# A decoder trunk on one core: merged attention matmuls, stick-breaking scores held in PSUM, even last projection chunks

## What was changed

`arg` no longer computes the scores again: it adds to what `z` left in PSUM, with three matmuls (384, 128 and 256 columns) in place of nine of 128. The fourth bank is kept for `z` and `arg`, so `z` of a head waits until `arg` of the head before is drained, and every other step turns through three banks. In the list `arg` now comes ahead of `sbT` and `z` of the same place. `z`, `out` and `sbo` take two matmuls in place of three, over the same columns. The indexer's heads are computed in pairs whose matmuls alternate between rows 0 to 63 and rows 64 to 127. The last two chunks, the first to be loaded, have 420 columns each instead of 512 and 328.

```diff
+LAST_W = (D_IN - (len(CHUNKS) - 2) * NW) // 2
+def first_col(n):
+    return n * NW if n < len(CHUNKS) - 1 else (len(CHUNKS) - 2) * NW + LAST_W
 def width(n):
-    return min(NW, D_IN - n * NW)
+    return NW if n < len(CHUNKS) - 2 else LAST_W
...
     for i in range(SB_HEADS + 2):
         a = []
+        if i >= 2:
+            a.append(("arg", i - 2))
         if i < SB_HEADS:
             a.append(("sbT", i))
         if 1 <= i <= SB_HEADS:
             a.append(("z", i - 1))
-        if i >= 2:
-            a.append(("arg", i - 2))
...
+TURNING = [s for s in FILLS if s[0] not in ("z", "arg")]
+TURN_AT = {s: n for n, s in enumerate(TURNING)}
+def held_by(step):
+    kind, h = step
+    if kind == "arg":
+        return []
+    if kind == "z":
+        return [("arg", h - 1)] if h else []
+    n = TURN_AT[step] - (BANKS - 1)
+    return [TURNING[n]] if n >= 0 else []
...
         def bank(step):
-            return pb[FILL_AT[step] % BANKS]
+            return pb[TURN_AT[step] % (BANKS - 1)] if step in TURN_AT else pb[BANKS - 1]
...
-                        f = FILL_AT[step]
-                        wait_drained(pe, l, *FILLS[max(f - BANKS, 0):max(f - BANKS + 1, 0)], *reads(kind, h))
+                        wait_drained(pe, l, *held_by(step), *reads(kind, h))
+                        if kind == "idx" and h % 2 == 0:
+                            wait_drained(pe, l, *held_by((kind, h + 1)))
...
                     elif kind == "idx":
-                        r = slice(IDX_DIM * (h % 2), IDX_DIM * (h % 2) + IDX_DIM)
-                        c = C_QI + (h // 2) * P
-                        mm(b[:, 0:P], pr[r, 0, c:c + P], dkv[r, 1, 0:P], start=True, stop=True)
-                        mm(b[:, P:TRI], pr[r, 1, c:c + P], dkv[r, 1, 0:SEQ], start=True, stop=True).then_inc(filled, 1)
+                        if h % 2 == 0:
+                            c = C_QI + (h // 2) * P
+                            for t, (at, end) in enumerate(((0, P), (P, TRI))):
+                                for side in range(2):
+                                    r = slice(IDX_DIM * side, IDX_DIM * (side + 1))
+                                    last = mm(bank((kind, h + side))[:, at:end], pr[r, t, c:c + P], dkv[r, 1, 0:end - at],
+                                              start=True, stop=True)
+                                    if t == 1:
+                                        last.then_inc(filled, 1)
...
                     elif kind == "out":
-                        mm(b[:, 0:P], dkv[:, h % 2, 2 * P:3 * P], dp[:, h % 2, 0:P], start=True, stop=True)
-                        mm(b[:, P:SEQ], dkv[:, h % 2, 2 * P:3 * P], dp[:, h % 2, P:SEQ], start=True, stop=False)
+                        mm(b[:, 0:SEQ], dkv[:, h % 2, 2 * P:3 * P], dp[:, h % 2, 0:SEQ], start=True, stop=False)
...
-                        for at, j, i in ((0, 0, 0), (P, 0, 1), (SEQ, 1, 1)):
-                            o = b[:, at:at + P]
-                            last = mm(o, cols(ck)[:, j, :], cols(cq)[:, i, :], start=True, stop=(kind != "arg"))
-                            if kind == "arg":
-                                mm(o, tab[:, T_SUM:T_SUM + P], sba[:, h, at:at + P], start=False, stop=False)
-                                if i == j:
-                                    last = mm(o, ident, tab[:, T_NSTRICT:T_NSTRICT + P], start=False, stop=True)
-                                else:
-                                    last = mm(o, tab[:, T_NONE:T_NONE + P], sba[:, h, SEQ:TRI], start=False, stop=True)
+                        if kind == "arg":
+                            mm(b[:, 0:TRI], tab[:, T_SUM:T_SUM + P], sba[:, h, :], start=False, stop=False,
+                               skip_group_check=True)
+                            mm(b[:, P:SEQ], tab[:, T_NONE:T_NONE + P], sba[:, h, SEQ:TRI], start=False, stop=False,
+                               skip_group_check=True)
+                            last = mm(b[:, 0:TRI].rearrange("p (b j) -> p b j", b=3)[:, 0:3:2, :], ident,
+                                      tab[:, T_NSTRICT:T_NSTRICT + P].unsqueeze(1).broadcast_to([P, 2, P]),
+                                      start=False, stop=True, skip_group_check=True)
+                        else:
+                            mm(b[:, 0:SEQ], cols(ck)[:, 0, :], cols(cq), start=True, stop=False)
+                            last = mm(b[:, SEQ:TRI], cols(ck)[:, 1, :], cols(cq)[:, 1, :], start=False, stop=True)
                         last.then_inc(filled, 1)
                     elif kind == "sbo":
-                        mm(b[:, 0:P], col(C_SBV + h * P, 0), sba[:, h, 0:P], start=True, stop=True)
-                        mm(b[:, P:SEQ], col(C_SBV + h * P, 0), sba[:, h, P:SEQ], start=True, stop=False)
+                        mm(b[:, 0:SEQ], col(C_SBV + h * P, 0), sba[:, h, 0:SEQ], start=True, stop=False)
```

More of the change, by code:

```diff
@@ L48 @@
 CHUNKS = [10, 11, 9, 8, 0, 1, 2, 5, 6, 4, 7, 3]
+LAST_W = (D_IN - (len(CHUNKS) - 2) * NW) // 2
+assert (len(CHUNKS) - 2) * NW + 2 * LAST_W == D_IN
 WO_CHUNKS = D_MODEL // NW
@@ L612, in _ @@
                         act.wait_ge(slots_free, freed(l, h))
-                        act.activation(pr[:, 0, n * NW:n * NW + width(n)], pp[2 * (c % 2)][:, 0:width(n)], ACT.Copy)
-                        act.activation(pr[:, 1, n * NW:n * NW + width(n)], pp[2 * (c % 2) + 1][:, 0:width(n)],
+                        a, w = first_col(n), width(n)
+                        act.activation(pr[:, 0, a:a + w], pp[2 * (c % 2)][:, 0:w], ACT.Copy)
+                        act.activation(pr[:, 1, a:a + w], pp[2 * (c % 2) + 1][:, 0:w],
                                        ACT.Copy).then_inc(chunk_out, 1)
@@ L1603, in blocks @@
     import numpy as np
-    units = [a[:, q * KU * P:(q + 1) * KU * P, n * NW:(n + 1) * NW] for n, q in order]
+    units = [a[:, q * KU * P:(q + 1) * KU * P, at:at + w] for at, w, q in order]
     out = np.zeros((a.shape[0], len(units), P, KU * NW), a.dtype)
@@ L1616, in layouts @@
     flat = {k: inputs[k].reshape((DEPTH * N_EXPERTS,) + inputs[k].shape[2:]) for k in ("w_gate", "w_up", "w_down")}
[L1617 to L1621, removed]
+    return {"w_in": blocks(inputs["w_in"], [(first_col(n), width(n), q) for n in CHUNKS for q in range(CHUNK_UNITS)]),
+            "w_o": blocks(inputs["w_o"], [(n * NW, NW, q) for n, q in WO_ORDER]),
+            "w_gate": blocks(flat["w_gate"], [(0, NW, q) for q in range(CHUNK_UNITS)]),
+            "w_up": blocks(flat["w_up"], [(0, NW, q) for q in range(CHUNK_UNITS)]),
+            "w_down": blocks(flat["w_down"], [(n * NW, NW, 0) for n in range(WO_CHUNKS)])}
 def kernel(**inputs):
```

## The computation

```python
proj = jnp.einsum('bsd,dn->bsn', x, w_in[l])          # 2048 -> 5960 columns
# stick-breaking attention, 6 heads of 128, per block of 128 queries
z = jnp.einsum('bqhd,bkhd->bhqk', q, k) * scale
log_rem = jnp.where(strict, jax.nn.log_sigmoid(-z), 0.0)
after = lax.cumsum(log_rem, axis=3, reverse=True) - log_rem
a = jnp.where(strict, jnp.exp(jax.nn.log_sigmoid(z) + after), 0.0)
y_sb = jnp.einsum('bhqk,bkhd->bqhd', a, v)
# indexer of the sparse attention, 8 heads of 64
rel = jax.nn.relu(jnp.einsum('bqhd,bkd->bqhk', q_idx, k_idx))
score = jnp.einsum('bqhk,bqh->bqk', rel, w_idx) * IDX_SCALE
# then top-64 keys per query, softmax over them, and p @ v for 6 heads of 128
```

## Where the time went without the edit

| | |
|---|---|
| time, median of 3 runs | 2179.24 us (2178.28 to 2181.96) |
| profiled execution | 2180.14 us, span 2177.9 us, granted clock 0.975 |
| TensorE busy | 1966.8 us, 90% |
| VectorE, ScalarE, GpSimd busy | 478.2, 269.7, 34.4 us |
| TensorE idle at the input projection's matmuls, until a DMA of the weights | 7.4 us, once, at the start |
| TensorE idle at the first output projection unit, until ScalarE drained `yT` | 6.7 us in 2 waits |
| DMA in the first fortieth of the span | 338 GB/s |
| `arg`: matmul records of line 922 / 924 / 926 / 920 (with `z`) | 72 / 48 / 24 / 192, each of 128 columns |

### One profiled run, no edit

How to read it: one execution, slowest core, us unless ns; L and a number is a source line. 1 busy time by engine, 2 the same in 40 slices (tenths; PEclk the granted TensorE clock), 3 DMA queues, 4 the chain that set the end, 5 groups by cost and what they waited for, 6 DMA issues and landing times.

```text
span 2177.9 us, 19773 instructions
## 1 busy us (share of the span) xinstructions
PE 1966.8 (90%) x7100; PEld 891.4 (41%) x7101; DVE 478.2 (22%) x954; ACT 269.7 (12%) x549; POOL 34.4 (2%) x40
## 2 busy tenths in 40 slices
PE   7999999998798898888899999999969888988885
PEld 3555554444442233222254555544445323332221
DVE  2131100314411111111321311013153111211115
ACT  2111330101010010000111114201011100100001
POOL 0000002000000000000000000110000000000000
PEclk9999999998899999999999999999979999999998
DMA  8433333352679969999944333334427799699994
GB/s 338 173 122 132 116 116 136 116 194 98 244 298 421 421 276 405 421 422 420 389 165 140 131 117 116 134 128 164 154 98 309 310 421 421 259 423 421 421 421 183
DMA packets 78028, 555.07 MB, mean 255 GB/s; under 512 B 9536, under 2 KB 9920, under 8 KB 11488
## 3 DMA queue, kind: packets, MB, share of 16 engines
q1 hardware_dynamic: 74304, 538.08, 62.0%
q10 hardware_dynamic: 3136, 11.97, 1.4%
q0 software_dynamic: 480, 3.61, 0.4%
HBM read 551.53 MB, written 2.10 MB: 254 GB/s over the span
## 4 chain that ended last, share of the span: by engine, by line
issue 64%; PE 23%; DMA 10%; DVE 2%; POOL 1%; ACT 0%; SPq 0%; ACTq 0%; POOLq 0%; DVEq 0%
PE pp L814 5%; PE pp L1022 5%; PE pb L1061 4%; DMA ring<-in_w_down 4%; DMA ring<-in_w_up 4%; PE pb L986 3%; PE pp L1048 3%; PE pp L800 2%; DMA proj<-in_in_b 1%; DMA ring<-in_w_gate 1%; POOL yT L556 0%; POOL proj L560 0%; POOL yT L558 0%; POOL yT L557 0%; PE pb L788 0%
## 5 line engine op out<-in xcount | busy, mean ns | idle before, releaser
L800 PE MATMUL pp<-ring,xT 128*128 128x512 f32 (+1 forms) x1536 | 656.4, 583 | 7.9 <-DMA ring<-in_w_in 7.4
L800 PEld LDWEIGHTS pp<-ring,xT 128*128 128x128 f32 x1536 | 289.0, 191 | 328.8 <-issue 308.5
L1022 PE MATMUL pp<-ring,proj 128*64 128x512 f32 x1024 | 230.3, 596 | 46.4 <-DMA ring<-in_w_up 42.4
L1061 PE MATMUL pb<-ring,ra 128*64 128x512 f32 x1024 | 234.6, 601 | 37.3 <-DMA ring<-in_w_down 35.6
L1022 PE MATMUL pp<-ring,xT 128*64 128x512 f32 x1024 | 226.1, 594 | 22.9 <-DMA ring<-in_w_up 22.5
L814 PE MATMUL pp<-ring,yT 128*128 128x512 f32 x512 | 222.2, 596 | 9.3 <-ACT yT L661 6.7
L1022 PEld LDWEIGHTS pp<-ring,proj 128*64 128x64 f32 x1024 | 77.4, 137 | 193.6 <-issue 193.6
L1478 DVE TENSOR_TENSOR yT<-yT,pp 128x512 f32<-128x512 f32 x128 | 87.8, 687 | 298.2 <-PE pp L1048 298.2
L1061 PEld LDWEIGHTS pb<-ring,ra 128*64 128x64 f32 x1024 | 74.3, 137 | 192.2 <-issue 192.2
L814 PEld LDWEIGHTS pp<-ring,yT 128*128 128x128 f32 x512 | 97.5, 191 | 131.5 <-issue 128.4
L1022 PEld LDWEIGHTS pp<-ring,xT 128*64 128x64 f32 x1024 | 75.2, 137 | 168.1 <-issue 167.8
(11 more groups left out here) (224 smaller groups left out, 976.4 us busy)
## 6 DMA issues: line engine op xcount, KB each, us to landing
ring<-in_w_gate SPq DMA_DIRECT2D x128, 1024.0 KB, 13.4
ring<-in_w_up SPq DMA_DIRECT2D x128, 1024.0 KB, 11.5
ring<-in_w_down SPq DMA_DIRECT2D x128, 1024.0 KB, 14.9
ring<-in_w_in SPq DMA_DIRECT2D x88, 1024.0 KB, 4.8
ring<-in_w_o SPq DMA_DIRECT2D x32, 1024.0 KB, 4.8
ring<-in_w_in SPq DMA_DIRECT2D x8, 656.0 KB, 18.3
kvup<-in_w_kv_up ACTq DMA_DIRECT2D x2, 1536.0 KB, 6.2
xs<-in_x SPq DMA_DIRECT2D x2, 1024.0 KB, 8.1
```

The costliest lines, as they stand in the source:

```text
L800: last = mm(pp[2 * (c % 2) + t][:, 0:w], xT[:, k, t * P:(t + 1) * P], w_slice(slot, kk, w), start=(k == 0), stop=(k == KT - 1))
L1022: last = mm(bank[rows, :], x[:, k, rows], w_slice((u + side) % RING, kk), start=(k == 0), stop=(k == KT - 1))
L1061: last = mm(y_bank[c % 2][rows, :], hT[:, kk * P + side * SIDE:kk * P + (side + 1) * SIDE], w_slice((u + side) % RING, kk), start=(kk == 0 ...
```

## Timing with the edit

New time over old: 1.0020, so close to no change.

The changed kernel takes 2185.18 us (median of 16 runs, 2182.33 to 2187.81) against 2180.24 us for the kernel before (16 runs, 2178.24 to 2184.59): a ratio of 1.0020, 95% interval 1.0012 to 1.0028. It is slower by 4.9 us, where some 4 us less was forecast and 2179 us was the upper end of the range. The profiled execution took 2182.33 us, with a span of 2180.0 us and a granted clock of 0.972. TensorE is as busy as before, 1966.9 us, with 232 records fewer.

What follows compares the result with a forecast made beforehand. TensorE was taken to set the pace where the change acts. Terms of -8.3, -1.7, -0.5, -0.3, +6.5 and +0.8 sum to -3.5 us; leaning a little further down, it predicted 2175.3 us, between 2170.5 and 2179.

Steps and rivals of the forecast that it cites:

- the wait of the last sbo: With three banks in turn, the last `sbo` waits for a late drain: 0.8 us added in all.
- The waits of z: `z` waits for the drain of `arg` just ahead: 3.2 us a layer, 6.5 us added in all.
- The gain of arg: `arg` falls from nine matmuls to 768 columns: 0.69 us in each of 12 heads, 8.3 us saved.
- The paired indexer heads: Alternated, a pair of indexer heads takes 0.65 us instead of 0.86: 0.21 us in 8 pairs, 1.7 us saved.
- The smaller first chunk: The first chunk is 0.18 MB smaller at 338 GB/s, so its first unit comes 0.5 us sooner.
- The rival for slower: Every `arg` pays the table load behind its wait, 1.3 us more in some eight heads: about 2186 us; slower had chance 0.04.

## Afterwards

### Why the prediction was wrong

**The main cause.** The kernel became slower because the fourth bank was given to `z` and `arg`, and the last `sbo` of each layer then had to wait for ScalarE to drain the first of its group of four. Put alone into the kernel before, this wait makes it slower by 0.22% (interval 0.12 to 0.31%), 4.8 us, which is the whole measured loss of 4.9 us. Taken out of the changed kernel alone, it gives back 0.26%, 5.7 us, and leaves 2181.08 us, ratio 0.9994 to before (0.9985 to 1.0003): the rest of the change, gains and other waits together, comes to nothing that can be told from noise.

**The step that failed: the wait of the last sbo at 0.8 us.** The forecast had seen this wait and sized it at 0.8 us in all; it cost 4.8 to 5.7 us. The path itself is longer by 0.93 us in layer 0 and 1.30 us in layer 1 (7.21 and 7.58 us from the group's first `sbo` to the output projection, against 6.28 us), 2.2 us. The other part, about 3 us, is put down to TensorE's clock. Before, TensorE did all four `sbo` and then waited once, 3.33 us. Now it waits 3.15 us, runs one `sbo` and waits 0.55 us.

Three things speak for the clock. The mean granted clock of the timed runs falls with this wait in each of three pairs of kernels: 0.9733 to 0.9714 in the kernel before, 0.9720 to 0.9701 in the changed one, 0.9730 to 0.9707 in the changed one with banks chosen so that `z` waits for nothing; the time rose by 4.8, 5.7 and 4.8 us. A fall of 0.002 over 2180 us is 4.4 us at full speed as an upper bound, since part of the slow time falls into idle or DMA-bound stretches. And in the traces the loss stands where the wait is: from the first of the four `sbo` to the last matmul of the output projection the two layers together take 237.96, 239.40 and 240.75 us without the wait and 243.31, 243.34 and 243.87 us with it, 3.1 to 5.4 us more. In the 30 us around it the granted clock is 0.89 in both layers of all three kernels with the wait, and between 0.89 and 1.00 in those without, so the clock often falls there anyway. No run changes the clock and leaves the path, so the split into 2.2 and 3 us is a difference and not a measurement. The prediction counted waits only at their own length; that they can be paid again in the clock was no term of its sum.

The Trainium skill, TensorE: Matmul & The Clock Gate, section HAM oscillation — how this bites in real kernels, says that long idle gaps of TensorE drop it to half the clock, so that the matmuls after a wait are paid at the slow rate. The trace agrees: behind the wait of 3.15 us the matmul of 256 columns took 1.01 us to the next start in the kernel where the last `sbo` waits and `z` doesn't, against 0.43 us among other matmuls. Not every wait of this kind does it here: around the 3.33 us in layer 1 of the kernel before the granted clock was 1.00.

**The waits of z: right in kind, somewhat short in size.** The forecast put `z` behind the drain of `arg` at 3.2 us a layer: 0.36 us at three heads, 1.35 us at the unit that ends a chunk, 0.8 us at the last. The stretch from the first transpose (`sbT`) to the first output (`sbo`) is 101.00 us with these waits and 97.41 us without, 3.6 us a layer; the single starts are late by 0.31, 1.40 and 0.75 us, and the first matmul behind each takes about 0.1 us more. In time, moving the waits away is worth 8.3 us for the two layers where the last `sbo` is free (ratio 0.9994 to 0.9956) and 9.2 us where it waits (1.0020 to 0.9978), against 6.5 forecast. The noise of these differences is some 3.6 and 2.6 us, so the path, 7.2 us, is the better measure.

**The gain of arg: right in the path, not borne out in the time.** 8.3 us were forecast for dropping 384 of 1152 columns in 12 heads. Without waits the stretch is 4.37 us shorter than before in each layer, 8.7 us for the two with the wider groups of `z`; with waits of 7.2 us only 1.6 us of it are left. The time gives less. With the nine matmuls of `arg`, the old order and four turning banks put back, and all else of the change kept, the ratio to before is 0.9976; with the merged `arg` and no bank waits it is 0.9956. That is 4.4 us (some 0.6 to 8 us with the noise) for 8.5 us of path. The mean granted clock goes from 0.9766 to 0.9730 between the two, which would account for the rest, but no run shows why.

**The paired indexer heads: wrong.** 1.7 us were forecast, and a pair of heads takes 0.86 us before and after. The 0.86 us had been read as 128, 256 and 256 columns in series, with one head partly under the next. That sum doesn't come out: at 0.22 us for 128 columns these 640 columns take 1.1 us, and 0.86 us is 512 columns. The records of the kernel before show what it was: the first matmuls of the two heads start at 112.778 and 112.791 us, and the second ones at 113.103 and 113.116 us, each pair 13 ns apart. The two row halves already ran at the same time in the old order, and there was nothing left to alternate. The 0.2 us above the 0.65 us of 384 columns stand at the two ends in both kernels: 0.21 us between the two records of a head's first matmul, where 0.11 us is usual, and 0.31 to 0.32 us from the last record to the next unit, where 0.22 us is. The Trainium skill, TensorEngine Tiling (Array Packing), section Key Properties, says that different tiles of the array can load weights and multiply in parallel; the trace agrees, in the kernel before too, by these 13 ns.

**The smaller first chunk: right as a wait, nothing in the time.** The first wait for weights fell from 7.4 to 6.5 us. The even chunks alone give a ratio of 0.9999 (0.9989 to 1.0010), so 0.5 to 1 us can't be told from nothing.

**The rival for slower named the wrong wait.** It was that the table load would stand behind the wait of `arg`. The load is ahead of it: 249.51 us for the load, 254.78 us for its Exp.

**The ledger.** By ratios to the kernel before: the whole change with banks that make nobody wait, 0.9956; the wait of the last `sbo` added, 0.9978; the waits of `z` added as well, 1.0020. The new matmuls and chunks gave 9.6 us, of which 5.2 us are there without the merge of `arg` (0.9976), and the banks that the merge needed took 14. Of the 8.8 us between forecast and result the last `sbo` is 4 to 5, the indexer 1.7, and the waits of `z` some 2.

**What stays open.** With the nine matmuls of `arg`, the old order and the four turning banks put back, the kernel takes 2176.82 us, 4.8 us less than before, though its paths are less than 2 us shorter; its mean clock is 0.9766 against 0.9733. That points to the clock for the rest, but which part of the change raises it wasn't isolated: the even chunks alone leave the time at 0.9999. The wider groups of `z`, `out` and `sbo` and the paired heads weren't run alone.

### What to carry to other kernels

When a change takes a bank out of a rotation, list for every step which earlier step now holds its bank and what else that drain's engine does before it; here the one step that mattered was at the far end of the stretch, not where the matmuls were merged. Price a new idle of TensorE next to one of several microseconds as its length plus what a slower clock costs behind it: here 2.2 us of path came to some 5 us, while waits of 0.3 to 1.4 us among matmuls cost about their length. And before counting on two halves of the array to overlap, read the start times of single records: they may overlap already.

### What the hardware showed

One more idle of 0.55 us in each layer, with one `sbo` of 384 columns between it and a wait of 3.1 us, went with a mean granted clock of the whole kernel lower by about 0.002 (0.9733 to 0.9714), although the kernel before had a wait of 3.33 us at the same place. The waits of `z`, of 0.3 to 1.4 us with matmuls all around, cost about their length: 8.3 and 9.2 us in two pairs of kernels, for 7.2 us of path and some 3 us of noise. A path shorter by 8.5 us through the merged `arg` gave 4.4 us of time, at a mean granted clock lower by 0.0036. And two row halves start 13 ns apart even when the two matmuls of one head are issued before those of the other.
